# An encoder layer on eight cores: the neighbour token put last and left out of the last projection, and one VectorE step moved three units down its list

## The diff under test

The host now hands each core its tokens so that the neighbour token is the last of the 1,025 in every core: the cores of a second half get their sequence reversed, with the first and the third tap of the convolution exchanged, and the host reverses their output. The last down-projection, its residual add, the final norm and the output therefore leave the 1,025th column out: `QL`'s last group has 256 columns and not 257, and `outT` holds 1,024 tokens. Attention and the projections keep 1,025 (`QA`, `QG`). Second, the three steps that follow a differential group are listed three units later: "rest" at 5 units behind the group's last one (2 before), "fin" at 11 (8) and "turned" at 14 (11). Fills of the same unit stand ahead of them in the list.

```diff
-QL = [(0, 384), (384, 384), (768, 257)]
-QA = QL
+QA = [(0, 384), (384, 384), (768, 257)]
+
+QL = [(0, 384), (384, 384), (768, 256)]
@@ def side_steps():
         if kind == "d" and p == 15:
-            side[u + 2].append(("rest", h, g))
-            side[u + 8].append(("fin", h, g))
-            side[u + 11].append(("turned", "d", h, g))
+            side[u + 5].append(("rest", h, g))
+            side[u + 11].append(("fin", h, g))
+            side[u + 14].append(("turned", "d", h, g))
@@
-    outT = nc.dram_tensor("outT", [D * Q], F32, kind="ExternalOutput").ap()
+    outT = nc.dram_tensor("outT", [D * 1024], F32, kind="ExternalOutput").ap()
@@ host, for core c
-        q0 = half * 1023
-        order = np.r_[q0:q0 + Q, 0:q0, q0 + Q:T]
+        order = np.arange(T) if half == 0 else np.arange(T)[::-1]
+        if half:
+            m["cst"] = cst.copy()
+            m["cst"][:, CS_CW:CS_CW + 88] = cst[:, CS_CW + 176:CS_CW + 264]
+            m["cst"][:, CS_CW + 176:CS_CW + 264] = cst[:, CS_CW:CS_CW + 88]
@@
-    return np.concatenate(tokens)[half:half + 1024]
+    return np.concatenate(tokens)[::-1] if half else np.concatenate(tokens)
```

## The program it belongs to

```python
def diff_attention(q, k, v, lam):
    ...
        p = jax.nn.softmax(s.astype(jnp.float32) * scale, axis=-1)
        a = (p[:, :, 0] - lam * p[:, :, 1]).astype(v.dtype)
        return jnp.einsum('bhqk,bkhd->bqhd', a, v)

def conv_ffn(h, w_up, conv_w, conv_b, w_down):
    u = depthwise_conv(h @ w_up, conv_w, conv_b)      # width 3, zero padded
    gate, val = jnp.split(u, 2, axis=-1)
    return (jax.nn.silu(gate) * val) @ w_down

        x = x + hybrid_mixer(rms_norm(x, g_mix_norm[l]), ...)
        x = x + memory_cross_attention(rms_norm(x, g_cross_norm[l]), ...)
        x = x + conv_ffn(rms_norm(x, g_ffn_norm[l]), w_up[l], conv_w[l], conv_b[l], w_down[l])
    return rms_norm(x, g_final)
```

## Where the time went without the edit

| | |
|---|---|
| median of 3 runs | 2469.47 us (2469.36 to 2469.94) |
| profiled execution: its own time, span of its slowest core | 2470.69 us, 2469.2 us |
| busy share: TensorE, VectorE, ScalarE, GpSimd | 97%, 50%, 40%, 6% |
| chain that ended last: TensorE, DMA, VectorE, issue | 95%, 2%, 2%, 1% |
| granted TensorE clock, mean of the cores | 0.991 to 0.992 |
| attention, 400 to 1100 us: TensorE busy, ScalarE busy, VectorE busy | 685.46, 464.89, 315.19 us of 700 |
| last 30 us: TensorE busy, DMA share, rate | 3.16 us, 0.86, 147 GB/s |
| DMA packets: all, under 512 B, under 2 KB | 39375, 3840, 11392 |

### Its profile

One profiled execution on the slowest core, in us unless ns is written; L12 is line 12 of the kernel. 1 busy time (PEld: TensorE's weight loads), 2 busy tenths in 40 slices (PEclk: granted clock), 3 DMA queues, 4 the chain that ended last, 5 costly groups with the idle time before them and its releaser, 6 DMA issues.

```text
span 2469.2 us, 45634 instructions; the slowest of 8 cores (2462.9 to 2469.2 us)
## 1 busy us (share of the span) xinstructions
PE 2396.1 (97%) x18100; PEld 1586.7 (64%) x18100; DVE 1233.9 (50%) x2162; ACT 990.1 (40%) x1457; POOL 137.3 (6%) x228
## 2 busy tenths in 40 slices
PE   6999998999999999999999999999999999999995
PEld 2444455777777777666666666666666666666664
DVE  5665574444444444353333335763466356536644
ACT  3424674888888876121112347220122022102232
POOL 0000011000000000000000000000000000000011
PEclk9999999999999999999999999999999999999998
DMA  9413122000001003374557531444345344454435
GB/s 226 139 39 52 35 52 46 9 9 9 6 8 32 9 6 53 73 123 81 117 112 155 102 52 27 77 84 72 68 78 89 66 77 75 82 91 77 81 60 137
DMA packets 39375, 171.93 MB, mean 70 GB/s; under 512 B 3840, under 2 KB 11392, under 8 KB 30976
## 3 DMA queue, kind: packets, MB, share of 16 engines
q0 software_dynamic: 29376, 131.94, 31.5%
q1 hardware_dynamic: 9792, 37.08, 5.0%
HBM read 292.53 MB, written 8.40 MB: 122 GB/s over the span
## 4 chain that ended last, share of the span: by engine, by line
PE 95%; DMA 2%; DVE 2%; issue 1%; ACT 0%; POOL 0%; DVEq 0%; ACTq 0%; POOLq 0%
PE ps L792 25%; PE ps L804 12%; PE ps L670 9%; PE ps L612 8%; PE ps L464 7%; PE ps L585 5%; PE ps L689 5%; PE ps L677 5%; PE ps L425 4%; PE ps L593 2%; PE ps L595 2%; DMA wdva<-wflat 2%; PE ps L395 2%; PE ps L528 1%; PE ps L557 1%; PE ps L701 1%
## 5 line engine op out<-in xcount | busy, mean ns | idle before, releaser
L792 PE MATMUL ps<-h,wslg 128*128 128x342 bf16 (+1 forms) x4224 | 615.8, 308 | 0.0
L792 PEld LDWEIGHTS ps<-h,wslg 128*128 128x128 bf16 x4224 | 409.8, 97 | 205.0
L973 ACT ACTIVATE pT<-ps 128x768 bf16<-128x768 f32 (+1 forms) x576 | 417.9, 740 | 80.3 <-PE ps L595 41.9
L1095 ACT ACTIVATE cbuf<-ubuf,cst 128x1025 f32<-128x1025 f32 x88 | 109.3, 1242 | 550.9 <-DVE ubuf L1127 550.9
L804 PE MATMUL ps<-aT,wslg 128*128 128x342 bf16 (+3 forms) x1848 | 270.0, 308 | 0.0
L804 PEld LDWEIGHTS ps<-aT,wslg 128*128 128x128 bf16 x1848 | 179.1, 97 | 89.8
L670 PE MATMUL ps<-hA,wslg 128*128 128x342 bf16 (+1 forms) x1440 | 224.2, 308 | 0.0
L612 PE MATMUL ps<-dv,pT 128*128 128x129 bf16 (+1 forms) x2304 | 194.9, 220 | 0.7
L612 PEld LDWEIGHTS ps<-dv,pT 128*128 128x128 bf16 (+1 forms) x2304 | 157.6, 105 | 42.9 <-issue 10.9
L670 PEld LDWEIGHTS ps<-hA,wslg 128*128 128x128 bf16 x1440 | 139.6, 97 | 69.4
L585 PE MATMUL ps<-dqm,dk 128*128 128x384 bf16 (+1 forms) x768 | 175.4, 310 | 4.8 <-DVE cqn L1305 3.8
(11 more groups left out here) (239 smaller groups left out, 2800.5 us busy)
## 6 DMA issues: line engine op xcount, KB each, us to landing
wslg<-wflat POOLq DMA_DIRECT2D x103, 512.0 KB, 5.9
wslg<-wflat POOLq DMA_DIRECT2D x23, 1024.0 KB, 13.4
wslg<-wflat POOLq DMA_DIRECT2D x28, 704.0 KB, 7.3
xst<-xkv SPq DMA_DIRECT2D x16, 1024.0 KB, 8.5
wsl<-wflat POOLq DMA_DIRECT2D x11, 1024.0 KB, 10.0
xa<-xq SPq DMA_DIRECT2D x2, 2050.0 KB, 17.4
xb<-xq SPq DMA_DIRECT2D x2, 2050.0 KB, 16.1
wxkv<-wflat POOLq DMA_DIRECT2D x4, 1024.0 KB, 21.9
```

What stands on the lines that cost most here:

```text
L792: m = pe.matmul(ps[:, b, 0:n], lhsT=wv[:, kc, :], rhs=h3[:, kc, c0:c0 + n], start=kc == 0, stop=kc == KC - 1)
L973: act.activation(out=pT[:, u % 4, :, 0:n], in_=ps[:, u % 2 * 2:u % 2 * 2 + 2, 0:n], func=AF.Exp, scale=float(64.0 ** -0.5 if kind == "d" e ...
```

## Timing with the edit

Faster: a run takes 0.6% less time than it did.

The changed kernel takes 2453.63 and 2455.96 us, mean 2454.8 us, against 2469.41 us before; the ratio is 0.994, 95% interval 0.9924 to 0.9956.

A forecast was written before the change was run, and what follows sets the result against it. TensorE was taken as the limit in attention, where the change acts, and transfer as the tail. 2469.5 - 5.4 (old wait) + 1.2 (new wait) - 0.1 (last projection) - 1.5 (tail) = 2463.7 us, range 2459.0 to 2467.5.

The forecast's parts named there:

- The step that failed: Tail after the last store's issue: transfer whose bytes hardly change, so 0 to 5 us less, likeliest 1.5.
- leftover packets of 4 bytes: Last group's stores: the 3,840 packets under 512 B may include such leftovers; reason for allowing 0 to 5 us.
- The wait in attention that was to go: Value projection waits for VectorE to empty the third query projection's bank; later weighing removes about 5.4 us in eight heads.
- The wait that was to come: Second value fill takes the first one's bank with one unit between: new wait 0.15 us a head, 1.2 us.
- The hand-over of the bank: Between the two value fills: VectorE's copy of 512 columns, estimated 0.8 us, with the hand-overs about 1.0.
- The work in between: Between the two value fills: six value products of 85 ns and two score products of about 165 ns, 0.84 us.
- What the list is worth: Attention, steps three units later: 5.4 us of waits go, 1.2 us of new wait comes.
- The way to a slower kernel: Bank taken one unit after its fill, emptied late by 1.5 us or more a head: 2475 us; slower 0.05.
- the term for TensorE: Last projection: one column in 257 of 176 products goes, below 0.1 us on TensorE.

## Review

### Why the prediction was wrong

The direction was right, the size was not: 5.7 us less were forecast (2463.7 us), and 14.6 us less were measured (2454.8 us against 2469.4, ratio 0.994, interval 0.9924 to 0.9956).

**The main cause of the outcome** is where in DRAM the runs of the last group's stores start and end. Before, the third group's output had rows of 257 floats, so its 2048 runs of 1,028 bytes (a run is what a store writes as one piece, here one row) started at multiples of 1,028 bytes; with 256 columns they start at multiples of 1,024. From the end of the last store's issue to the end of the program it took 16.19 us before and 4.48 us after (means of the eight cores): 11.7 of the 13.8 us by which the mean span fell. With the change of the columns alone, and the list as before, the kernel ran at 0.9937 of the time before (0.9923 to 0.9951), as much as the whole change gained. With both parts of the change, but each row of the last group stored 1,028 bytes behind the last one, it ran at 0.9995 (0.9982 to 1.0007): the gain is gone though a column less is computed and stored.

**The step that failed: the tail was sized by its bytes.** The prediction saw that the time behind the last store's issue was transfer, said that "the bytes hardly change", and allowed 0 to 5 us, likeliest 1.5. It measured 11.7. The experiments showed that the time of those stores hangs on whether the runs start and end at multiples of 32 bytes in DRAM; an end that does not is called cut here. Runs of 1,028 bytes in rows of 1,088 bytes, with the rear end cut, gave a tail of 12.05 us; rows of 1,028 bytes, where most runs are cut at both ends, gave 16.19 to 18.61 us; no cut ends gave 4.48 to 4.94 us, whether the rows lay 1,024, 1,056 or 1,088 bytes apart.

The guess that the slow part might be leftover packets of 4 bytes failed too: the packets are 39375 before and after, and 3840 of them are under 512 bytes in both. Runs of 1,028 bytes were not split into more packets; each packet of the last group took longer, about 91 ns more (mean of the eight cores).

Signs of it could have been read before the change. In the trace of the kernel before, stores of 768 KB in runs of 1,536 bytes landed 3.6 us after their issue, and one of 642.5 KB in runs of 1,028 bytes took 17.3 us (part of that in the queue behind others); slices at 350 to 370 GB/s stand a few microseconds ahead of slices at 76 to 145 GB/s, with the DMA engines hardly idle (share 0.98 from 2452 to 2468 us). The profile's mean of 147 GB/s for the last 30 us hid the two rates in one number. Two rates on one queue, for runs of 1,536 and of 1,028 bytes, point to the runs and not to the bandwidth; what about the runs it is took the experiments.

The Trainium skill's page "DMA: Bandwidth & Descriptors", section "How a descriptor splits into AXI transactions", has a beat of 32 bytes and transactions that must start at a multiple of 256 bytes, so that a run which starts elsewhere also pays beats for the bytes ahead of it. That section speaks of what a transaction reads, and what these stores read are rows in SBUF that lie alike in all the kernels. Carried over to the writes in DRAM, as an estimate from its figures, a run of the last group would take at most 40 beats where an aligned one of 1,024 bytes takes 32, a quarter more, and runs of 1,024 bytes in rows of 1,056 would take 3.5 beats more on the mean, 11%. The measurement differs on both counts: cut ends added 60 to 109 ns to about 50, and rows of 1,056 bytes added 1 ns. A grain of 32 bytes or less does not contradict the beat of 32, but the beats are not the price. Nor does the threshold of 512 bytes on the same page of the Trainium skill (section "Specifications", below it the engine reads, modifies and writes) cover it: these runs are twice as long. The HBM reads on the page of the profile, 292.53 MB in both kernels, show no added reads. Why a cut end costs this much stays open.

**The wait in attention that was to go went.** TensorE waited 5.4 us, in eight times, for VectorE to empty the third query projection, since the weighing of the second differential group stood ahead of that step in VectorE's list. With the weighing three units later that wait is gone in all eight cores.

**The wait that was to come came, and was larger: 3.1 us instead of 1.2.** The second value projection now takes the bank of the first one, one unit later, as foreseen. The hand-over of the bank, 0.95 us, was sized well (about 1.0; the copy in it took 0.69 us and not 0.8). The work in between was sized at 0.84 us and took 0.56. Two slips made that. The scores of that unit, two ahead, belong to the third query group with 257 columns: two such products take 0.22 us to the next one, while the 165 ns that were counted for each are the pace of 384 columns (0.32 us for two) and stand in none of the rows that were given. And 85 ns a value product was the line's busy time by its count, while in the timeline the six products let the scores start 0.34 us after their own start, 57 ns each. So 0.38 us a head is waited and not 0.15.

**What the list is worth** is then 5.4 - 3.1 = 2.3 us by the waits and not 4.2. With the later list alone, and 257 columns as before, the kernel ran at 0.9997 of the time before (0.9986 to 1.0008). That rules out 5 us and is in line with 2, but doesn't show it in the time of the slowest core; the mean span of the eight cores fell by 0.8 us. The traces show the exchange of the waits, and a last store issued about 2 us earlier (2449.86 to 2447.81 us, mean of the cores, in the whole change).

**The way to a slower kernel** that the prediction named, a bank handed over 1.5 us late in each head, did not come about: 0.4 us was the longest. And the term for TensorE, one column in 257 of the last projection's 176 products, was put below 0.1 us: 132 of them took 14.90 us before and 14.78 us after in the timelines of the slowest cores, so it is nearer 0.16 us (an estimate), too small to be seen in the time.

### What to carry to other kernels

Look at the rates of a store queue slice by slice, and not at its mean: a queue that is busy all the time at a third of the rate that it had a few microseconds earlier may be limited by how its runs lie, and padding the rows in DRAM to a multiple of 32 bytes cost nothing here (rows of 1,056 and of 1,088 bytes gained as much as rows of 1,024). Nothing runs beside the stores behind the last instruction, so 2048 badly placed runs at the end of a 2.45 ms program cost 11.7 us, five times what a reordering in its attention stage gained by the waits. When a step is moved in a list to free a shared bank, count what stands between the two uses from the timeline of that very unit, with the shapes that it has there.

### What the runs showed of the hardware that was not expected

- A DMA store from SBUF to DRAM in runs of about 1 KB took longer where the runs do not start and end on a small grain in DRAM: 60 ns more for runs with the rear end cut, and 91 to 109 ns more for runs most of which are cut at both ends, on about 50 ns for 1,024 bytes. With starts and ends at multiples of 32 bytes there was no such cost (1 ns in rows of 1,056 bytes). A finer grain was not tried.
- No cost of this kind shows for the start of the same runs in SBUF: the rows there lie 4,100 bytes apart (1,025 floats), so that most start off a multiple of 32, in the changed kernel, with its tail of 4.48 us, as in the slow ones.
